# A recurrent layer's core: prompt chunks of 32 positions instead of 16, their matrices as two 64x64 blocks a head on the array's diagonal, and the first output-weight rows loaded at the core's end

**Trace summary.** How to read it: one execution, slowest core, us unless ns; L and a number is a source line. 1 busy time by engine, 2 the same in 40 slices (tenths; PEclk the granted TensorE clock), 3 DMA queues, 4 the chain that set the end, 5 groups by cost and what they waited for, 6 DMA issues and landing times. The chain is left out here.

```text
span 2710.0 us, 34589 instructions
## 1 busy us (share of the span) xinstructions
PE 2499.7 (92%) x13968; PEld 1395.7 (52%) x13968; DVE 729.8 (27%) x1328; ACT 430.5 (16%) x875; POOL 136.3 (5%) x180
## 2 busy tenths in 40 slices
PE   7999999999998988887999887999999999999996
PEld 4656765555555767776445555333343443333332
DVE  1045802121212645654301223021111111111112
ACT  1021013323333322221002210000000000000001
POOL 0000003001100012220000000000000000000000
PEclk9999999999998999997999976999999999999998
DMA  5622343777773211010543123999999999999996
GB/s 171 183 63 93 113 151 101 258 249 258 270 265 123 78 30 23 6 27 19 191 159 120 63 91 145 409 410 404 405 404 379 386 404 396 373 393 405 404 420 239
DMA packets 198790, 615.16 MB, mean 227 GB/s; under 512 B 37567, under 2 KB 113150, under 8 KB 147502
## 3 DMA queue, kind: packets, MB, share of 16 engines
q1 hardware_dynamic: 186045, 572.78, 55.2%
q0 software_dynamic: 10272, 35.96, 4.0%
q10 hardware_dynamic: 2320, 4.23, 0.4%
HBM read 600.66 MB, written 15.01 MB: 227 GB/s over the span
## 5 line engine op out<-in xcount | busy, mean ns | idle before, releaser
L362 PE MATMUL bank<-ht,w 128*128 128x320 f32 (+1 forms) x1888 | 568.0, 443 | 3.7 <-PEq L1570 2.6
L2598 PE MATMUL bank<-wexp,fr 128*64 128x512 f32 x2048 | 451.0, 596 | 4.7 <-issue 3.2
L362 PEld LDWEIGHTS bank<-ht,w 128*128 128x128 f32 (+1 forms) x1888 | 343.4, 193 | 140.8 <-issue 31.2
L2598 PEld LDWEIGHTS bank<-wexp,fr 128*64 128x64 f32 x2048 | 147.0, 137 | 293.5 <-issue 292.5
L2651 PE MATMUL bank<-wexp,ut 128*64 128x512 f32 x1024 | 223.5, 594 | 11.3 <-ACT ut L2561 11.0
L2516 DVE TENSOR_TENSOR x<-x,bank 128x512 f32<-128x512 f32 x160 | 110.1, 688 | 384.2 <-PE bank L2610 376.2
L2651 PEld LDWEIGHTS bank<-wexp,ut 128*64 128x64 f32 x1024 | 72.0, 137 | 152.5 <-issue 136.5
L2578 PE MATMUL bank<-oh,hn 128*128 128x256 f32 x512 | 129.4, 396 | 7.0 <-DVE oh L2502 5.6
L1187 PE MATMUL bank<-work,fr 128*128 128x512 f32 x256 | 115.0, 608 | 6.7 <-DMA work<-in_w_out 6.4
L2610 PE MATMUL bank<-ys,sg 128*128 128x512 f32 x256 | 115.8, 606 | 2.0 <-ACT sg L2551 2.0
L2578 PEld LDWEIGHTS bank<-oh,hn 128*128 128x128 f32 x512 | 93.2, 192 | 45.0 <-issue 27.2
(11 more groups left out here) (425 smaller groups left out, 2469.9 us busy)
## 6 DMA issues: line engine op xcount, KB each, us to landing
wexp<-in_w_e SPq DMA_DIRECT2D x384, 1024.0 KB, 11.8
w<-in_w_in SPq DMA_DIRECT2D x29, 2048.0 KB, 8.8
work<-in_cache_k SPq DMA_DIRECT2D x64, 512.0 KB, 5.5
x<-in_cache_v POOLq DMA_DIRECT2D x64, 512.0 KB, 5.8
work<-in_w_out SPq DMA_DIRECT2D x4, 2048.0 KB, 19.4
work<-in_w_out SPq DMA_DIRECT2D x2, 4096.0 KB, 13.1
work<-in_w_cq SPq DMA_DIRECT2D x1, 4096.0 KB, 13.7
ckk<-in_cache_mem_k SPq DMA_DIRECT2D x8, 512.0 KB, 7.8
```

Source lines behind the costliest of these rows:

```text
L362: ins = e.matmul(self.bank[self.bank_no[n]][:width, 0:TOK], self.w[:, c % 2, k, j:j + width], self.ht[:, k, :], start=(k == 0), stop=(k == ...
L2598: ins = e.matmul(half(bank[u // 4], a_), xg[buf][:, kk, P * h + SLOTS * a_:P * h + SLOTS * a_ + SLOTS], w[:, u % RING, a_, DE * k:DE * k + ...
```

**Starting point.**

| what | value |
|---|---|
| median of 3 runs (lowest, highest) | 2713.04 us (2710.89, 2713.91) |
| the profiled execution's own time, and its span in the trace | 2711.66 us, 2710.0 us |
| busy over the span: TensorE, weight loads, DVE, ScalarE | 2499.7 us (92%), 1395.7 us (52%), 729.8 us (27%), 430.5 us (16%) |
| mean granted TensorE clock, share of full speed | 0.957 |
| 1180 to 1220 us (two quads): TensorE, DVE busy, clock | 32.80 us, 19.79 us, 1.00 |
| 1220 to 1260 us (two quads): TensorE, DVE busy, clock | 33.38 us, 24.27 us, 0.95 |
| 1260 to 1300 us (end of the core, start of the next stage): TensorE, DVE busy, clock | 23.61 us, 16.88 us, 0.59 |
| 1300 to 1340 us (group norm and output product): TensorE, DVE busy, clock | 40.00 us, 14.52 us, 0.96 |

**Computes.**

```python
def rwkv_group(fs, wkv0, ...):
    ...
    def step(S, inp):
        r_t, k_t, v_t, kk_t, a_t, w_t = inp
        sa = jnp.einsum('bhij,bhj->bhi', S, -kk_t)
        S = S * w_t[:, :, None, :] + sa[..., None] * (kk_t * a_t)[:, :, None, :] + v_t[..., None] * k_t[:, :, None, :]
        return S, jnp.einsum('bhij,bhj->bhi', S, r_t)
    ...
    S_T, y = lax.scan(step, wkv0.astype(jnp.float32), seq)
    ...                                   # group norm of y, bonus, gate
    return out.astype(fs.dtype), S_T

def post_mixer(x, rw_out, at_out, ...):
    x = x + jnp.concatenate([rw_out, at_out.astype(rw_out.dtype)], axis=-1) @ w_out
    x = x + cross_attend(rmsnorm(x, g_cross), mk, mv, w_cq, w_co)
    return x + moe_ffn(rmsnorm(x, g_ffn), ...)
```

**Patch.** A prompt chunk has 32 positions, so a tile has four chunks and a group of two tiles eight serial steps where it had sixteen. For each head and 128-position tile only the two 64x64 blocks on the diagonal are made; each matmul of the prompt quads becomes two with 64 rows and 64 columns of the array. Prompt quads do five iterations instead of four, sample quads three instead of four. The bank of the last products is now two banks, so that a wait on its reader comes earlier. The attention half of the mix input is loaded when the last quad's first products are done, the first 512 columns' upper rows of `w_out` when its last ones are, and four of the output products stand before the last serial step; the two halves of the weight buffer change places.

```diff
@@ -30,7 +30,7 @@
 AT = NH * HD
 IDXW = NH ** -0.5 * HD ** -0.5
 CH = 512
-CP, CS = 16, 8
+CP, CS = 32, 8
 PAST, PAGE, NPG = 1024, 128, 8
 KEYS = PAST + SS
 NEG = -1.0e30
...
@@ -748,11 +748,12 @@
     so_turned, so_read = sem("so_turned"), sem("so_read")
     so_out = R["s_so"]
     cch = sem("core_dve_chain")
-    nit = 4
-    E = 4
+    NIT = (5, 5, 3)
+    E = HD // CP
     MAPB, ADDB = (2, 3), (4, 5)
     QYB, CHB = 6, 7
-    SQB = [(2, 3), (4, 5), (6,)]
+    QYH = (6, 2)
+    SQB = [(2, 3), (4, 5), (2, 3), (4, 5)]
     ident = cw("ident")
     GROUPS = [(hg, ti) for hg in range(2) for ti in (2, 0, 1)]
     NGR = len(GROUPS)
...
+        elif odd and c % (CP // 16) == CP // 16 - 1:
+            yield "step", gi - 1, c // (CP // 16)
         if place == 15 and ti:
             yield "export", gi - 1, c
 
+    x_at, sq_at = counts()
     with nc.Block() as block:
         @block.sync
         def _(sp):
...
+            nq = len(list(quads()))
+            sp.wait_ge(ab_made, 6 * nq)
+            sp.dma_start(fr[:, 8:16, :], ao_d).then_inc(R["s_ao"], 16)
+            sp.wait_ge(qy_made, nq)
+            load_high_rows(sp, I, R, 0)
             retire(sp)
 
         @block.gpsimd
@@ -871,20 +885,23 @@
...
+                nit = NIT[ti]
                 for it in range(nit - 1):
-                    for place in places(ti, q, it + 1):
-                        chain(gi, place)
+                    if it < 3:
+                        for place in places(ti, q, it + 1):
+                            chain(gi, place)
                     for half in range(2 if it < nit - 2 else 1):
                         a.wait_ge(sq_made, ns + 1)
-                        a.activation(pw[:, it % 2, half, :, 0:m], bank[SQB[it][half]][:, 0:4 * m].rearrange("t (h s) -> t h s", h=4),
+                        a.activation(pw[:, it % 2, half, :, 0:SS], bank[SQB[it][half]][:, 0:4 * SS].rearrange("t (h s) -> t h s", h=4),
                                      ACT.Copy).then_inc(sq_read, 1)
                         ns += 1
...
@@ -949,24 +966,29 @@
                 for i in range(4 if ti < 2 else 0):
                     v.wait_ge(ab_made, 6 * k + i + 1)
                     dst = (ab, ak)[i // 2]
-                    v.tensor_tensor(dst[:m, i % 2::2, :, 0:m],
-                                    bank[2 + i][:m, 0:4 * m].rearrange("s (h a t) -> s h a t", h=2, a=2),
-                                    two.unsqueeze(1).to_broadcast([m, 2, 2, m]), ALU.mult).then_inc(ab_read, 1)
+                    v.tensor_tensor(dst[:, i % 2::2, :, 0:SS],
+                                    bank[2 + i][:, 0:4 * SS].rearrange("s (h a t) -> s h a t", h=2, a=2),
+                                    two.unsqueeze(1).to_broadcast([P, 2, 2, SS]), ALU.mult).then_inc(ab_read, 1)
...
                 v.wait_ge(qy_made, k + 1)
-                np_ = 2 * nf
-                v.tensor_tensor(qys[:, gi % 2, 0, 2 * q:2 * q + np_, 0:m], bank[QYB][:, 0:np_ * m].rearrange("p (a t) -> p a t", a=np_),
-                                ar[:, 1, hp:hp + np_, t0:t0 + m], ALU.add).then_inc(qy_read, nf)
-                v.tensor_copy(qys[:, gi % 2, 1, 2 * q:2 * q + np_, 0:m], bank[QYB][:, np_ * m:2 * np_ * m].rearrange("p (a t) -> p a t", a=np_)).then_inc(qy_read, nf)
+                if ti == 2:
+                    v.tensor_tensor(qys[:, gi % 2, 0, :, 0:m], bank[QYB][:, 0:4 * m].rearrange("p (a t) -> p a t", a=4), ar[:, 1, hp:hp + 4, t0:t0 + m],
+                                    ALU.add).then_inc(qy_read, 2)
+                    v.tensor_copy(qys[:, gi % 2, 1, :, 0:m], bank[QYB][:, 4 * m:8 * m].rearrange("p (a t) -> p a t", a=4)).then_inc(qy_read, 2)
+                for r in range(2 if ti < 2 else 0):
+                    part, got = slice(SS * r, SS * r + SS), bank[QYH[r]][:, 0:4 * SS].rearrange("p (b a t) -> p b a t", b=2, a=2)
+                    v.tensor_tensor(qys[:, gi % 2, 0, 2 * q:2 * q + 2, part], got[:, 0], ar[:, 1, hp:hp + 2, t0 + SS * r:t0 + SS * r + SS], ALU.add)
+                    v.tensor_copy(qys[:, gi % 2, 1, 2 * q:2 * q + 2, part], got[:, 1]).then_inc(qy_read, 1)
...
@@ -1058,11 +1084,13 @@
                 if k:
                     e.wait_ge(map_read, f0)
                     e.wait_ge(add_read, f0)
+                    e.wait_ge(qy_read, 2 * f0)
                 for i, src in enumerate((t4, kk)):
                     for h in range(4):
                         if ti < 2:
-                            ins = e.matmul(bank[2 + 2 * i + h % 2][:, (h // 2) * 2 * m:(h // 2 + 1) * 2 * m], half(src[:, hp + h // 2, tok], h),
-                                           half(ar[:, :, hp + h // 2, tok], h), start=True, stop=True)
+                            for r in (0, 1):
+                                ins = e.matmul(half(bank[2 + 2 * i + h % 2][:, (h // 2) * P:(h // 2 + 1) * P], r), half(src[:, hp + h // 2, tok], h)[:, SS * r:SS * r + SS],
+                                               half(ar[:, :, hp + h // 2, tok], h)[:, :, SS * r:SS * r + SS], start=True, stop=True)
...
-                if k:
-                    e.wait_ge(qy_read, 2 * f0)
                 e.wait_ge(tm_read, 2 * k + 2)
                 for h in range(4):
                     if ti < 2:
...
+                        for r in (0, 1):
+                            ins = e.matmul(half(bank[(6, 1)[h % 2]][:, (h // 2) * SS:(h // 2 + 1) * SS], r), half(ar[:, 0, hp + h // 2, tok], h)[:, SS * r:SS * r + SS],
+                                           half(t4[:, hp + h // 2, tok], h)[:, SS * r:SS * r + SS], start=True, stop=True)
@@ -1090,43 +1117,46 @@
                     chain(gi, place)
 
                 def each(out, lhs, rhs):
-                    if ti < 2:
-                        return e.matmul(out, lhs, rhs, start=True, stop=True)
                     e.matmul(half(out, 0), half(lhs, 0), half(rhs, 0), start=True, stop=True)
                     return e.matmul(half(out, 1), half(lhs, 1), half(rhs, 1), start=True, stop=True)
                 vh = (lambda h: tm[:, h // 2, 3, cols(h)]) if ti < 2 else (lambda h: tms[:, h, 3, :])
                 e.wait_ge(ab_read, 6 * k + 4)
                 for h in range(4):
-                    ins = each(bank[0][:, h * HD:(h + 1) * HD], ak[:, h, 0, 0:m], vh(h))
+                    ins = each(bank[0][:, h * HD:(h + 1) * HD], ak[:, h, 0, 0:SS], vh(h))
                 ins.then_inc(akv_made, 1)
                 e.wait_ge(ab_read, 6 * k + 6)
...
+                nit = NIT[ti]
                 for it in range(nit):
                     if it:
-                        e.wait_ge(x_added, 4 * k + it)
-                        e.wait_ge(sq_read, 5 * k + (2, 4, 5)[it - 1])
-                    up = (lambda h: ab[:, h, 0, 0:m]) if it == 0 else (lambda h: pw[:, (it - 1) % 2, 0, h, 0:m])
-                    lo = (lambda h: a1[:, h, 0:m]) if it == 0 else (lambda h: pw[:, (it - 1) % 2, 1, h, 0:m])
+                        e.wait_ge(x_added, x_at[k] + it)
+                        e.wait_ge(sq_read, sq_at[k] + min(2 * it, 2 * nit - 3))
+                    up = (lambda h: ab[:, h, 0, 0:SS]) if it == 0 else (lambda h: pw[:, (it - 1) % 2, 0, h, 0:SS])
+                    lo = (lambda h: a1[:, h, 0:SS]) if it == 0 else (lambda h: pw[:, (it - 1) % 2, 1, h, 0:SS])
                     for h in range(4):
                         ins = each(bank[it % 2][:, h * P:(h + 1) * P], up(h), xx[:, h, :])
                     ins.then_inc(xm_made, 1)
                     if it < nit - 1:
                         for h in range(4):
-                            ins = each(bank[SQB[it][0]][:, h * m:(h + 1) * m], lo(h), up(h))
+                            ins = each(bank[SQB[it][0]][:, h * SS:(h + 1) * SS], lo(h), up(h))
                         ins.then_inc(sq_made, 1)
                     if it < nit - 2:
                         for h in range(4):
-                            ins = each(bank[SQB[it][1]][:, h * m:(h + 1) * m], up(h), lo(h))
+                            ins = each(bank[SQB[it][1]][:, h * SS:(h + 1) * SS], up(h), lo(h))
                         ins.then_inc(sq_made, 1)
-                    for place in places(ti, q, it + 1):
+                    if it < 4:
+                        for place in places(ti, q, it + 1):
+                            chain(gi, place)
+                for spot in range(nit + 1, 5):
+                    for place in places(ti, q, spot):
                         chain(gi, place)
-                e.wait_ge(x_added, 4 * k + 4)
+                e.wait_ge(x_added, x_at[k + 1])
                 e.wait_ge(bv_spread, 4 * k + 4)
                 if ti < 2:
                     for p_ in range(2):
                         for h in (2 * p_, 2 * p_ + 1):
                             for r in (0, 1):
-                                ins = e.matmul(half(bank[MAPB[r]][:, 4 * HD * p_:4 * HD * (p_ + 1)], h), half(xx[:, h, 0:HD], r),
+                                ins = e.matmul(half(bank[MAPB[r]][:, E * HD * p_:E * HD * (p_ + 1)], h), half(xx[:, h, 0:HD], r),
```

(122 more changed lines are left out.)

19 lines of the change are left out of this document (8 added, 11 removed).

**Effect.** New time over old: 0.9752, so faster.

The changed kernel takes 2646.18 us (median of four runs; 2639.84 to 2646.64) against 2713.32 us: the ratio is 0.9752, with a 95% interval of 0.9736 to 0.9769, so it is 67 us faster. The profiled execution spans 2644.4 us, 65.6 us less than before.

A forecast was written before the change was run, and what follows sets the result against it. The prediction took TensorE's in-order issue to bound the core. It summed 44 us from the quads and 18 us from the core's end and next stage to 62 us, took off 8 us for new waits, and forecast 2659 us (2640 to 2685).

The forecast's parts named there:

- TensorE's issue sets the pace of the core: In the core, TensorE issues its instructions in order and sets the pace, with short gaps within a quad.
- the series of products and squares would gain 0.4 us a quad: Prompt quad's series of X products and squares: 8.8 us to 7.6 us, about 0.8 us given back to waits between iterations.
- the products around the series and DVE's masks would give 3.5 us a quad: Around the series: 2 us less a quad by using four array quarters, 1.5 us by DVE's halved masks and first product.
- Two serial steps fewer, 2 us a quad beside prompt steps: In four quads beside prompt steps: two steps of about 1 us of TensorE each go; 6 us in all per quad.
- 3 us for each quad beside sample steps: The four prompt quads that run beside sample steps, whose steps stay: 3 us less each.
- 8 us for the sample quads: The two sample quads of the core: 8 us less together.
- The core's end, 10.6 us less, 2.5 us given back to the early products: Core's end: four of eight steps, 2.65 us apart, go, saving 10.6 us; four early products cost back some 2.5 us.
- The next stage, 10.5 us: Stage after the core: the 6.44 us wait for weights and four products of 1.03 us each go.
- 8 us taken off for new waits: Whole forecast: 8 us subtracted from the summed gain of 62 us for new waits.
- the shorter matmuls would lower the clock through the core: Rival for the whole core: a lower granted clock eats the gain, giving about 2725 us; chance of slower 0.05.

**Why the prediction was right in its outcome, and where its steps missed.**

The prediction was 2659 us (2640 to 2685) and faster; measured were 2646.2 us. The main cause of the gain is the smaller TensorE work of the 64x64 blocks in the recurrent core: the squares and the products ahead of and behind the series take between half and two thirds of their time, because the blocks halve the columns of their data, of their weights or of both. With the blocks alone (chunks of 16 positions, loads late, the redundant fourth sample iteration dropped) the kernel takes 2658 us where the kernel before took 2715 us in the same comparison, and the core 273.7 instead of 322.8 us; TensorE's busy time in the core falls by 47.1 of those 49.2 us. The dropped sample iteration is a small part of that: the two sample quads became 3.1 us shorter. The longer chunks alone, with full matrices, give 2711 us, which is 0.2% less than before. Nor is the clock the cause: the longer chunks alone raised the granted clock over the core from 0.93 to 0.95 and left the core at 320.1 us, while the blocks alone had 0.94.

What the core took, by groups of its ten quads (a quad is four heads and one tile of positions), in us, from the start of one quad's transposes to the next one's in each timeline:

| kernel | 2 sample quads | 4 prompt quads beside sample steps | 3 prompt quads beside prompt steps | last quad and end | core | next stage |
|---|---|---|---|---|---|---|
| before | 64.7 | 126.3 | 77.4 | 54.5 | 322.8 | 57.3 |
| chunks of 32 alone | 57.1 | 135.5 | 83.8 | 43.6 | 320.1 | 56.9 |
| blocks alone | 61.6 | 102.3 | 60.8 | 48.9 | 273.7 | 58.0 |
| both | 57.2 | 110.5 | 64.6 | 35.4 | 267.6 | 57.8 |
| both, early loads | 57.2 | 108.6 | 62.0 | 37.8 | 265.7 | 49.8 |
| both, early loads and products (the change) | 57.2 | 108.6 | 62.0 | 41.6 | 269.3 | 46.2 |

Step by step:

- **That TensorE's issue sets the pace of the core: borne out.** Its length and TensorE's busy time fell by almost the same (53.5 and 54.3 us).
- **That the series of products and squares would gain 0.4 us a quad (1.2 us of work, 0.8 us given back to waits): it gained nothing, as the work was mis-sized.** Without its serial steps the series took 9.7 us before and 10.2 us after, in an undisturbed quad beside prompt steps. TensorE was busy in it for 8.9 us before, as forecast (8.8 us), but for 8.5 us after and not 7.6 us. The 0.98 us that the prediction took for a set of the kernel before was a third of the 2.94 us of a whole group, up to the end of its last matmul; its 0.47 us for a set of blocks was a distance from start to start. From start to start a set took 0.89 us before; after, a set of squares takes 0.47 us and a set of products with X still 0.89 us, so nine sets of 8.0 us became twelve of 7.7 us (from start to start, in sum). The waits grew from 0.8 to 1.7 us, close to the 0.8 us given: ScalarE's copy of the squares leaves TensorE idle for 0.56 us after each of three iterations. The Trainium skill, "TensorEngine Tiling (Array Packing)", Performance Considerations, says that after a fourfold speedup by tiling the copy out of PSUM may become the bottleneck; the trace agrees so far, with a twofold speedup of the squares, that this copy ends each of those three waits.
- **That the products around the series and DVE's masks would give 3.5 us a quad: right in size, but not for the reason given.** The part ahead of the series went from 6.4 to 4.6 us, the part behind it without steps from 5.0 to 3.4 us. Map and addend are halved by the longer chunks. The prediction had these products use four quarters of the array where one or two were used; but before, the first and the last ones already ran in pairs, each on one half, the first ones (256 columns of data) every 0.21 us and the last ones (128 columns) every 0.11 us. After, they run in fours with half the columns, every 0.11 us (128 columns) and every 0.06 us (64 columns). So it is the halved columns that pay: the last products took 0.88 us instead of 1.53 us. The Trainium skill, "TensorEngine Tiling (Array Packing)", Overview, counts four independent tiles in the 64x64 form; the trace agrees, as four such matmuls start within 0.02 us and each takes 0.22 us.
- **Two serial steps fewer, 2 us a quad beside prompt steps: right in itself** (1.04 us a step before). The 6 us forecast for such a quad were 5.1 us: 26.9, 25.2 and 25.3 us became 21.4, 20.0 and 20.6 us. What the prediction did not say is that the longer chunks pay for this saving with the iteration that they need: with the blocks and chunks of 16 the series takes 7.4 us without steps, 2.8 us less than with five iterations, and the same three quads take 60.8 us, against 62.0 to 64.6 us with chunks of 32.
- **3 us for each quad beside sample steps: too small.** They gained 4.4 us each (126.3 to 108.6 us for four). TensorE's idle time in these four went only from 21.8 to 22.5 us, while in the three beside prompt steps it went from 10.7 to 13.2 us: sample steps stand between the iterations and fill most of the new waits.
- **8 us for the sample quads: right**, 7.5 us.
- **The core's end, 10.6 us less, 2.5 us given back to the early products: the second term was mis-sized.** The eight lone steps took 20.4 us before, the four of the kernel with early loads but no early products 10.2 us. The four products hold up the last step by 5.1 us (7.81 us where the step before took 2.75 us), as the core is at the low clock there and they take 6.0 us; over the whole core they cost 3.6 us (269.3 against 265.7 us without them).
- **The next stage, 10.5 us: right**, 11.2 us. The 6.44 us wait for weights is gone, by the early load: without the products the stage takes 49.8 us, with the load late too 57.8 us. The other 3.6 us are the moved products, and the core pays 3.6 us for them. They gain nothing.
- **8 us taken off for new waits: the step that failed.** The longer waits between iterations had been priced already (0.8 us a quad), and no further 8 us came: TensorE's idle time grew by 3.3 us in the first nine quads and fell by 2.5 us in the last quad and the end, where there are four lone steps less, so by 0.8 us over the whole core. Without this term the sum, 62 us, stands against 64.7 us measured over the core and the next stage. That it comes so near is in part luck: 5.7 us too little for the quads beside sample steps stand against 4.3 us too much for the other parts of the core.
- **That the shorter matmuls would lower the clock through the core: did not happen.** The granted clock over the core was 0.93 before and 0.96 after.

What stays open: how much the longer chunks give on top of the blocks. With the loads late, the medians differ by 6.6 us (2658.1 us with chunks of 16, 2651.5 us with chunks of 32) and the cores by 6.1 us, but the two ratios' intervals overlap, and the clock decides on several us of it: the lone steps at the core's end took 1.95 us each with chunks of 32, at the high clock, and mostly 2.65 us with chunks of 16, at the low one. The gain lies in the last quad and the end (48.9 to 35.4 us) and the second sample quad (34.1 to 29.6 us), and the added iteration gives 7.5 to 11.9 us of it back in the seven other prompt quads, by the trace taken.

**What to carry to other kernels.**

Where matrices are block diagonal and TensorE's instruction stream is the limit, computing only the diagonal blocks on separate quarters of the array pays where both the data and the weights are then 64 columns wide (two sets of squares from 1.78 to 0.93 us, the last products from 1.53 to 0.88 us), and not where the data keep 128 columns (0.89 us for a set of products with X in both kernels). Take the price of a set before and after in the same way, from start to start or from start to end. Price a longer chunk on both sides before taking it: here it shortened the serial chain but added an iteration to every prompt quad, and it paid only at the core's end, where the chain stands alone, and in the second sample quad, which runs beside prompt steps. Work moved into the gap of a serial chain on the same engine held up the chain's next step by about its own length less the gap (6.0 us in a gap of 0.83 us cost 5.1 us), and gained nothing; the load moved there cost the core nothing that these runs show (265.7 us with it, 267.6 us without) and took 8 us out of the next stage.

**What the runs showed of the hardware that was not expected.**

- The pace of these f32 matmuls, at the high clock, went by the longer of two lengths, the columns of data and the array columns of the weights, and not by how many ran side by side. With 128 columns of data, single ones of 128x128, pairs of 128x64 or 64x64 and groups of four of 64x64 all started every 0.11 us. With 64 columns of data and weights of 64x64, pairs and groups of four both started every 0.06 us; but eight matmuls with 64 columns of data and weights of 128x128 (the last ones ahead of the series, before) still started every 0.11 us. So 48 matmuls of 64x64 on all four quarters took 0.88 us, one every 0.014 us.
- The clock at the core's end differs between runs of nearly the same code: lone steps took 1.95 us with both changes and late loads, and 2.75 us in the change itself from 1214.81 us on, both with TensorE idle for 0.83 us in each step. What decides it is not shown by these runs.
